# Attention heads mixed in pairs with values as weights and probabilities normalized before they are turned; three weight splits moved from VectorE to GpSimd

## The edit

- The mix takes the values as the stationary operand (64 columns wide) and the turned probabilities as the moving one (128 columns); two heads write the two halves of the partitions of one output, which comes out turned. So there are 4 mixes of 12 products instead of 8 of 6.
- The probabilities are scaled by 1/sum on VectorE before they are turned, not after the mix. The turn waits for that.
- The four turns of the attention half of the concatenation, and their wait, go away; its hi and lo parts are read from SBUF.
- The lo parts of chunk GV 1 and of both R chunks are made by GpSimd, that of GV 1 ahead of the third `x_before` tile.
- The two projection chunks wait for 4 mixes instead of 8.

```diff
-    ON_POOL = (C_OUT, C_OUT + 1, C_OUT + 2, C_OUT + 3, C_WQ, C_WQ + 1)
+    ON_POOL = (C_GV + 1, C_R, C_R + 1, C_OUT, C_OUT + 1, C_OUT + 2, C_OUT + 3, C_WQ, C_WQ + 1)
...
-        W.left.update({("M", 0): (m["kx_done"], KD), **{("M", 1 + i): (m["mixed"], AH) for i in range(3)}})
+        W.left.update({("M", 0): (m["kx_done"], KD), **{("M", 1 + i): (m["mixed"], AP_) for i in range(3)}})
...
             for i, t in enumerate(X_ORDER):
+                if i == 2:
+                    W.lo(pool, C_GV + 1)
...
-            def output(h):
+            def normalize(h):
                 dve.wait_ge(m["exped"], h + 1)
                 steps(V.reciprocal(inv[:, h:h + 1], den[:, h:h + 1]))
-                dve.wait_ge(m["mixed"], h + 1)
-                TS(cat[:, GW + h * AD:GW + (h + 1) * AD], ps[:, 7, CW:CW + AD],
-                   inv[:, h:h + 1], None, ALU.mult).then_inc(m["mixed_read"], 1)
+                TS(probs[h % 2], probs[h % 2], inv[:, h:h + 1], None, ALU.mult).then_inc(m["softmax"], 1)
+
+            def output(i):
+                dve.wait_ge(m["mixed"], i + 1)
+                V.tensor_copy(att_T[:, i * P:(i + 1) * P], ps[:, 7, CW:CW + P]).then_inc(m["mixed_read"], 1)
...
                         maximum(h)
-                        if h:
-                            output(h - 1)
+                        if h and h % 2 == 0:
+                            output(h // 2 - 1)
+                        normalize(h)
...
-                if u == ATT + 1:
-                    W.lo(dve, C_GV + 1)
-                if u == KX + 3:
-                    W.lo(dve, C_R)
...
-                if u == KX + KD + 2:
-                    W.lo(dve, C_R + 1)
...
             def turn(h):
-                pe.wait_ge(m["exped"], h + 1)
+                pe.wait_ge(m["softmax"], 2 * h + 2)
...
-            def mix(h):
-                pe.wait_ge(m["pT_ready"], h + 1)
-                if h:
-                    pe.wait_ge(m["mixed_read"], h)
-
-                pe.wait_ge(m["unit_copied"], KT_TILES * (1 + h // 4))
+            def mix(i):
+                pe.wait_ge(m["pT_ready"], 2 * i + 2)
+
+                pe.wait_ge(m["unit_copied"], KT_TILES * (1 + i // 2))
+
                 for t in range(KT_TILES):
-                    last = mm(ps[:, 7, CW:CW + AD], probsT[h % 2][:, t, :], v_att[:, t, h * AD:(h + 1) * AD],
-                              start=(t == 0), stop=(t == KT_TILES - 1))
+                    for j in range(2):
+                        h = 2 * i + j
+                        last = mm(ps[j * AD:(j + 1) * AD, 7, CW:CW + P], v_att[:, t, h * AD:(h + 1) * AD], probsT[j][:, t, :],
+                                  start=(t == 0), stop=(t == KT_TILES - 1), skip_group_check=True)
...
-                    if 0 < h <= AH:
-                        mix(h - 1)
+                    if 0 < h <= AH and h % 2 == 0:
+                        mix(h // 2 - 1)
...
-                turn_cat(0)
```

More of the change, by code:

```diff
@@ L315, in mix_stage @@
         cat, opened = s["hT_raw"][:, 0:D], s["hT_raw"][:, D:D + GW]
+        att_T = cat[:, GW:D]
         a_place = xg
@@ L360, in mix_stage @@
                  "cum_ready dq_ready qexp kexp qd_ready kd_ready sufexp kend_ready unit_done unit_copied intra_done "
-                 "attn_zero attn_ready opened kx_done kx_hi kx_lo xb_hi xb_lo kend_hi kend_lo state_done state_ready high_begun scored topped exped "
+                 "attn_zero attn_ready opened kx_done kx_hi kx_lo xb_hi xb_lo kend_hi kend_lo state_done state_ready high_begun scored softmax exped "
                  "pT_done pT_ready mixed mixed_read o_done o_summed o_ready cat_done catT_hi "
@@ L518, in gpsimd @@
                     .then_inc(m["xb_lo"], 1)
-            for n in W.ON_POOL:
+            for n in W.ON_POOL[1:]:
                 W.lo(pool, n)
@@ L633, in expo @@
             def expo(h):
-                act.wait_ge(m["topped"], h + 1)
+                act.wait_ge(m["softmax"], 2 * h + 1)
                 A(probs[h % 2], probs[h % 2], ACT.Exp, bias=low[:, h:h + 1], scale=float(AD) ** -0.5,
@@ L649, in cat_hi @@
             def cat_hi(g):
-                act.wait_ge(m["cat_done"], g + 1)
                 w = (CAT[g].stop - CAT[g].start) * P
-                A(catT[0][:, CAT[g], :].rearrange("p k t -> p (k t)"), ps[:, 7, 0:w], ACT.Copy).then_inc(m["catT_hi"], 1)
+                if g == 0:
+                    act.wait_ge(m["mixed_read"], AP_)
+                else:
+                    act.wait_ge(m["cat_done"], 1)
+                A(catT[0][:, CAT[g], :].rearrange("p k t -> p (k t)"), ps[:, 7, 0:w] if g else att_T, ACT.Copy)\
+                    .then_inc(m["catT_hi"], 1)
             for u in range(U):
@@ L863, in maximum @@
                     scale=1.0, scalar=LOWEST, op0=ALU.add, op1=ALU.max, accum_out=top[:, h:h + 1]))
-                TS(low[:, h:h + 1], top[:, h:h + 1], -float(AD) ** -0.5, None, ALU.mult).then_inc(m["topped"], 1)
+                TS(low[:, h:h + 1], top[:, h:h + 1], -float(AD) ** -0.5, None, ALU.mult).then_inc(m["softmax"], 1)
             def copy_pT(h):
@@ L868, in copy_pT @@
                 if h >= 2:
-                    dve.wait_ge(m["mixed"], h - 1)
+                    dve.wait_ge(m["mixed"], h // 2)
                 V.tensor_copy(probsT[h % 2].rearrange("p t q -> p (t q)"),
                               ps[:, 6:8, :].rearrange("p b c -> p (b c)")[:, 0:KEYTOK]).then_inc(m["pT_ready"], 1)
-            def output(h):
+            def normalize(h):
                 dve.wait_ge(m["exped"], h + 1)
                 steps(V.reciprocal(inv[:, h:h + 1], den[:, h:h + 1]))
-                dve.wait_ge(m["mixed"], h + 1)
-                TS(cat[:, GW + h * AD:GW + (h + 1) * AD], ps[:, 7, CW:CW + AD],
-                   inv[:, h:h + 1], None, ALU.mult).then_inc(m["mixed_read"], 1)
+                TS(probs[h % 2], probs[h % 2], inv[:, h:h + 1], None, ALU.mult).then_inc(m["softmax"], 1)
+            def output(i):
+                dve.wait_ge(m["mixed"], i + 1)
+                V.tensor_copy(att_T[:, i * P:(i + 1) * P], ps[:, 7, CW:CW + P]).then_inc(m["mixed_read"], 1)
             def kx_part(k):
@@ L916, in cat_lo @@
                 w = (CAT[g].stop - CAT[g].start) * P
-                TT(catT[1][:, CAT[g], :].rearrange("p k t -> p (k t)"), ps[:, 7, 0:w],
+                TT(catT[1][:, CAT[g], :].rearrange("p k t -> p (k t)"), ps[:, 7, 0:w] if g else att_T,
                    catT[0][:, CAT[g], :].rearrange("p k t -> p (k t)").bitcast(F32), ALU.subtract).then_inc(m["catT_lo"], 1)
@@ L930, in vector @@
                     kx_part(u - KX)
-                if u == ATT + 1:
-                    W.lo(dve, C_GV + 1)
-                if u == KX + 3:
-                    W.lo(dve, C_R)
                 if u == KX + KD + 1:
                     copy_state()
-                if u == KX + KD + 2:
-                    W.lo(dve, C_R + 1)
                 if u == ATT + 2 * AH:
-                    output(AH - 1)
+                    output(AP_ - 1)
             cat_lo(0)
@@ L1137, in score @@
                 if i:
-                    pe.wait_ge(m["topped"], 2 * i)
+                    pe.wait_ge(m["softmax"], 2 * (2 * i - 1) + 1)
                 else:
@@ L1154, in turn @@
             def turn(h):
-                pe.wait_ge(m["exped"], h + 1)
+                pe.wait_ge(m["softmax"], 2 * h + 2)
                 if h:
                     pe.wait_ge(m["pT_ready"], h)
-                    pe.wait_ge(m["mixed_read"], h)
+                    if h >= 2:
+                        pe.wait_ge(m["mixed_read"], h // 2)
                 else:
@@ L1206, in outputs @@
                 if c == 0:
-                    pe.wait_ge(m["topped"], AH)
+                    pe.wait_ge(m["softmax"], 2 * (AH - 1) + 1)
                     pe.wait_ge(m["unit_copied"], plain[-1] - 2)
@@ L1218, in outputs, with turn_heads @@
                 last.then_inc(m["o_done"], 1)
[L1220 to L1228, removed]
+            def turn_heads():
+                pe.wait_ge(m["o_ready"], GH)
+                pe.wait_ge(m["mixed_read"], AP_)
+                for i, k in enumerate(range(CAT[1].start, CAT[1].stop)):
                     last = nc.tensor.transpose(ps[:, 7, i * P:(i + 1) * P], cat[:, k * P:(k + 1) * P], ident[:])
@@ L1295, in tensor @@
                 if c == 1:
-                    turn_cat(1)
+                    turn_heads()
             pe.wait_ge(m["catT_lo"], 2)
```

## What the kernel has to compute

```python
scores = jnp.einsum('brnqhd,brnkhd->brnhqk', qb, kk) * (hd ** -0.5)
lse = jax.nn.logsumexp(scores, axis=-1)
probs = jnp.exp(scores - lse[..., None])
o = jnp.einsum('brnhqk,brnkhd->brnqhd', probs, vv)
...
oa = rms_norm(oa, g_gla_out[i]).reshape(bsz, slen, GLA_WIDTH) * jax.nn.silu(ra)
ob = dilated_mixture(qb, kb, vb).reshape(bsz, slen, DSW_WIDTH)
x = x + jnp.concatenate([oa, ob], axis=-1) @ w_out[i]
x = x + peer(rms_norm(x, g_peer[i]), ...)   # 128 gathered experts per token
```

## Where the time went without the edit

| what | value |
|---|---|
| time, median of 3 runs | 662.02 us (660.8 to 662.43) |
| profiled execution, its time / span of its slowest core | 665.32 us / 663.5 us |
| busy over the span: TensorE, VectorE, ScalarE, GpSimd | 77%, 61%, 45%, 30% |
| stretch 142 to 175 us: TensorE busy | 33.00 of 33.00 us |
| same stretch: VectorE, ScalarE, GpSimd busy | 15.21, 9.71, 1.83 us |
| chain that ended last: share of gathered expert rows' DMA | 33% |
| same chain: six turns L1162 / a head's mix L1173 | 0.66 to 0.88 / 1.28 to 1.48 us |

### One profiled run, no edit

One profiled execution on the slowest core, in us unless ns is written; L12 is line 12 of the kernel. 1 busy time (PEld: TensorE's weight loads), 2 busy tenths in 40 slices (PEclk: granted clock), 3 DMA queues, 4 the chain that ended last, 5 costly groups with the idle time before them and its releaser, 6 DMA issues.

```text
span 663.5 us, 7140 instructions; the slowest of 8 cores (654.5 to 663.5 us)
## 1 busy us (share of the span) xinstructions
PE 513.7 (77%) x2440; PEld 339.4 (51%) x2440; DVE 404.0 (61%) x902; ACT 295.6 (45%) x641; POOL 197.5 (30%) x154
## 2 busy tenths in 40 slices
PE   6999989999998847758658668657767766866665
PEld 5998979989997723314324324324323322422245
DVE  4964587644333597568468558558558568543467
ACT  5731736533355434534434434434443444533354
POOL 0000112140046643433334334325334334333100
PEclk9999999999999959998997998998998978999998
DMA  8854233420499789999999999999999999999971
GB/s 234 281 175 123 73 116 104 163 92 1 136 314 325 250 292 323 344 339 355 325 335 340 330 343 336 328 338 335 319 345 340 328 350 324 339 342 339 338 274 55
DMA packets 28228, 178.21 MB, mean 269 GB/s; under 512 B 3872, under 2 KB 4512, under 8 KB 8096
## 3 DMA queue, kind: packets, MB, share of 16 engines
q0 software_dynamic: 18432, 134.23, 59.7%
q1 hardware_dynamic: 9616, 43.40, 20.5%
q10 hardware_dynamic: 144, 0.14, 0.1%
HBM read 176.83 MB, written 0.52 MB: 267 GB/s over the span
## 4 chain that ended last, share of the span: by engine, by line
PE 41%; DMA 38%; DVE 11%; ACT 6%; issue 2%; POOL 1%; SPq 0%; DVEq 0%; POOLq 0%; ACTq 0%
DMA x_rows<-in_experts,x_expert 33%; PE ps L1706 11%; PE ps L975 7%; PE ps L984 5%; DVE x_rows L1597 4%; PE ps L1003 3%; PE ps L1185 3%; PE ps L1280 2%; DVE w_L L195 2%; DMA m_late_raw<-in_w_chunks 2%; PE ps L1759 2%; PE ps L1173 1%; DMA hT_raw<-in_xT 1%; DMA w_H_raw<-in_w_chunks 1%; POOL x_rows L1399 1%
## 5 line engine op out<-in xcount | busy, mean ns | idle before, releaser
L1706 PE MATMUL ps<-x_rows,x_diag 128*128 128x512 f32 x508 | 260.0, 639 | 107.9 <-ACT x_diag L1440 106.6
L1597 DVE CUSTOM_DVE_ANT_0 x_rows<-x_rows,xg 128x1024 f32<-128x1024 f32 x128 | 156.1, 1224 | 139.8 <-DMA x_rows<-in_experts,x_expert 139.4
L1399 POOL DMA_INDIRECT x_rows<-in_experts,x_expert x128 | 147.7, 1154 | 249.6 <-PE ps L1706 236.4
L1706 PEld LDWEIGHTS ps<-x_rows,x_diag 128*128 128x128 f32 x508 | 91.7, 199 | 231.3 <-ACT x_diag L1440 160.0
L1431 ACT ACTIVATE x_acts<-x_dots,s_norm 128x1 f32<-128x1 f32 x128 | 37.6, 294 | 215.3 <-DVE x_dots L1597 214.7
L975 PE MATMUL ps<-w_H,big 128*128 128x256 f32 x320 | 61.1, 286 | 0.0
L1440 ACT ACTIVATE x_diag<-s_ident,x_weight 128x128 f32<-128x128 f32 x127 | 51.0, 401 | 4.1
L1678 PE MATMUL ps<-big,hT 128*128 128x256 f32 x152 | 52.0, 425 | 0.2 <-issue 0.2
L975 PEld LDWEIGHTS ps<-w_H,big 128*128 128x128 f32 x320 | 50.8, 191 | 0.7 <-issue 0.6
L975 PE MATMUL ps<-w_L,big 128*128 128x256 f32 x160 | 45.2, 283 | 0.0
L1434 ACT ACTIVATE x_weight<-x_gate,x_acts 128x1 f32<-128x1 f32 x128 | 37.7, 295 | 4.2
(11 more groups left out here) (311 smaller groups left out, 816.8 us busy)
## 6 DMA issues: line engine op xcount, KB each, us to landing
w_L_raw<-in_w_chunks SPq DMA_DIRECT2D x13, 1024.0 KB, 7.6
big_raw<-in_w_chunks SPq DMA_DIRECT2D x8, 1024.0 KB, 13.8
big_raw<-in_x_before SPq DMA_DIRECT2D x6, 512.0 KB, 3.6
w_H_raw<-in_w_chunks SPq DMA_DIRECT2D x3, 1024.0 KB, 9.9
m_late_raw<-in_w_chunks SPq DMA_DIRECT2D x2, 1024.0 KB, 12.5
x_rows<-in_experts,x_expert POOLq DMA_INDIRECT x128
m_k_place_raw<-in_xT SPq DMA_DIRECT2D x3, 512.0 KB, 11.2
hT_raw<-in_xT SPq DMA_DIRECT2D x2, 512.0 KB, 9.1
```

The lines of the kernel that those rows point to most:

```text
L1399: nc.gpsimd.indirect_dma_start(rows[i % RING][:], None, a["experts"], bass.IndirectOffsetOnAxis(ap=expert[:, i:i + 1], axis=0))\
L1597: V.tensor_tensor_reduce(out=u, in0=u, in1=xg[:], scale=1.0, scalar=0.0, op0=ALU.mult, op1=ALU.add, accum_out=dots[:, i:i + 1]).then_inc(m ...
L1706: last = mm(ps[:, 4 + half, :], diag[i % DIAG][:], rows[i % RING][:, D + half * BANK:D + (half + 1) * BANK], start=(i == 0), stop=(i == LA ...
```

## Timing with the edit

The kernel now needs 0.78% more time.

Timed beside each other, the changed kernel took 1.0078 of the time of the kernel before, 95% interval 1.0058 to 1.0098. The runs behind that ratio are 666.49 and 667.42 us for the change, 660.8, 662.02 and 662.43 us before. Some executions of every kernel here, the one before included, had the cores of one die, or of both, at a lower clock; comparisons leave them out, and where the profiled execution was one of them (three of the experiments, cores 6 and 7 low), only cores 0 to 5 are read.

The account below looks back on a forecast made before the run. The end was to hang on the third projection chunk's DMA, queued behind the kx units. Mixes saving 1.7 to 4.1 us and 0.5 us less wait, against scaling costs, gave 0 to 2 us, likeliest 1: 661.0 us, range 658.8 to 663.6.

Parts of the forecast that it names:

- scaling at head 0 was to cost TensorE some 0.4 us: Attention stage, head 0: the scaling before the turn adds some 0.4 us to the path.
- the wait at head 1 was to go: Attention stage, head 1: about 0.5 us of TensorE's wait goes, where VectorE's split took 4.43 us.
- what follows the attention stage was to move with it: After the kx units, which end 0 to 2 us sooner, likeliest 1 us: the rest moves with them.
- the four turns of the concatenation, saved by the change, were to lie off the path: Concatenation's attention half: the four turns saved lie off the path; no size given.
- when the chunk lands hangs on when the kx units end: Third projection chunk's DMA: its landing hangs on the kx units' end, hardly on the last mix's end.
- Eight chunks at the queue's rate: DMA queue after the kx units: eight 1 MB chunks at 307 GB/s take about 27 us.
- two column halves overlap: Pair mixes on TensorE: one takes 1.4 us if two column halves run concurrently, 2.6 us one after the other.
- the uncovered path at odd heads: Heads 3 and 5: copies, maximum, exponential and scaling outlast the product and its neighbours by about 1 us, uncovered by a mix.
- what the attention stage gains without the hold-ups: Attention stage: the kx units end 0 to 2 us sooner, 1 us in the likeliest case.
- The way to slower that was named: Attention stage: halves do not overlap, GpSimd holds up scaling, turn 0 waits about 2 us more: 664 us; slower rated 0.12.

## Afterwards

### Why the prediction was wrong

The prediction was 661.0 us with a range of 658.8 to 663.6, likeliest no change and rather faster than slower; the change took 666.49 and 667.42 us and is 0.8% slower. The main cause is that VectorE has to wait while GpSimd subtracts, at two places on the path. The first is the new scaling: at head 0 it took 2.92 us and at head 1 1.73 us, against 0.62 us where GpSimd is idle. The second is the root in the norm of the linear-attention heads, which the diff does not touch: on two of eight cores two products of 128x4 numbers took 4.58 and 4.42 us instead of 0.16, on a third core one operation took 4.45. With two waits added on GpSimd, so that it starts one subtraction after head 0's scaling and another after the root, the same change took 0.9986 of the time before (0.9965 to 1.0007), where without them it took 1.0078. The waits brought back the old time and no more: the kernel before with nothing but the three splits moved to GpSimd took 0.9987 (0.9960 to 1.0014), so the pairing of heads shows no gain in the time beyond that of the splits.

- *The step that failed first: scaling at head 0 was to cost TensorE some 0.4 us, and the wait at head 1 was to go.* The sum took the scaling as if GpSimd were idle beside it. TensorE waited 2.55 us at head 0 and 1.51 us at head 1 (0.53 us before).
- *The second step that failed: what follows the attention stage was to move with it, set by one DMA, the third projection chunk, and the four turns of the concatenation, saved by the change, were to lie off the path.* Off the path they were, but they stood ahead of ScalarE's copy and rounding, and so of a GpSimd subtraction. Without them the subtraction began 1.64 instead of 2.08 us after the start of a 2.2 us root, and held it up on every core where the weights were there in time; on three of eight cores the end then waited for the root and not for that DMA. That the turns are the reason is read from the traces: both kernels that keep them, with the splits on either engine, show no root held up. They were not put back into the changed kernel. With only the wait at head 0 added, four cores had the root held up and needed 107.4 to 108.1 us from the first maximum to the first gather, the other four 102.7 to 103.6 us; the time was 1.0040 of before.
- *Right: when the chunk lands hangs on when the kx units end.* Eight chunks at the queue's rate were put at 27 us; the third projection chunk landed 27.0 to 30.0 us after the first load behind the kx units in the change, 27.2 to 31.4 us before.
- *Right: two column halves overlap.* A mix of two heads was put at 1.4 us and took 1.46. The Trainium skill, on the page "TensorEngine Tiling (Array Packing)", section "Key Properties", says that different tiles can load weights and multiply in parallel; the trace agrees, with 24 matrix instructions in 1.46 us where 12 took 1.28 before, and those of the two halves beginning 0.007 us apart, each such pair 0.11 us after the one before.
- *Right in kind, too high: the uncovered path at odd heads.* Put at about 1 us at heads 3 and 5, it was 0.53 us. The scaling took 0.62 us and not the maximum's 0.87, which is part of the difference.
- *Right: what the attention stage gains without the hold-ups.* Put at 0 to 2 us, it is 1.5 us (48.2 to 46.7 us). Half of it, 0.75 us, came from moving the three splits alone.
- *The way to slower that was named* (the halves do not overlap, and the first turn waits 2 us more behind GpSimd, 664 us) was half of what happened, for half of its reason: the halves did overlap. It lacked the clock, head 1 and the root, and was rated the unlikely case, although the kernel before already showed VectorE's split at 4.43 us beside a GpSimd subtraction and 2.27 us alone.

How much of the 0.8% each place has is not settled as a sum. With GpSimd made to wait for the root alone, the time stayed at 1.0076 (1.0049 to 1.0103), although the worst core's stretch from first maximum to first gather fell from 112.0 to 108.0 us. A reading that fits, argued and not shown: the slowest core sets the time, and as long as either hold-up is left, some core is late by either. The worst core of that stretch was 105.3 us before, 112.0 in the change, 108.0 (of six cores read) and 108.1 with one wait, 103.8 with both. Nor was it tried what the clock's fall costs apart from the wait that precedes it.

### What to carry to other kernels

Before an operation goes onto VectorE's part of the critical path, look at what GpSimd does at that moment, and whether VectorE's operation reads its operands from SBUF; ordering GpSimd's long operations behind the short ones cost two semaphore waits and gave back 0.9% here. Work that is removed off the path still sets when others start: ask what now begins sooner, and beside what it will run. And after a wait of TensorE on the path, read the granted clock of the stretch that follows, core by core: the wait may be only part of the price.

### What the hardware showed

- VectorE's operation does not slow down beside GpSimd's, it waits out the whole of it: 0.16 us became 4.58, and a scaling of 0.62 us ended 0.4 us after GpSimd's end. Products of two SBUF operands and the scaling (one SBUF operand in, SBUF out) were held up; the maximum and the copies out of PSUM were not (0.95 to 0.96 us beside GpSimd). The Trainium skill, page "SBUF — State Buffer", section "Who interferes with whom", says the same: a VectorE instruction with two SBUF inputs, or one in a 2-port mode, into which a tensor_scalar can enter, contends with a GpSimd instruction that reads SBUF, and the one that comes second blocks until the first is done. The trace agrees, with the numbers above.
- The length of the held-up operation does not matter: 128x4 numbers lost 4.4 us each, two in a row, as GpSimd had a second subtraction ready when the first ended.
- The same wait of 2.55 us was followed by a fall of TensorE's clock on five cores and not on three, in one execution of one program; it split the length of the stage into two groups 1.3 to 1.5 us apart.
